# A mixture-of-experts tail: the last pass's rows placed by a 0/1 product on chip, and the first modulations split four and four

### What does this kernel compute?

```python
m = jax.nn.silu(cvec) @ w + b                  # six parts of 1024: shift, scale, gate, twice
...
gate = einsum(softmax(top_2(t @ router_w + router_b)), one_hot)
for e in range(N_EXPERTS):
    out = out + gate[:, e:e + 1] * swiglu(t, w1[e], w3[e], w2[e])
...
x = layer_norm(ALPHA * x + g2 * out, ln[2], ln[3])
```

### What does the change do?

In the last pass VectorE makes a 0/1 matrix (slot by token) from the rows' numbers. GpSimd fetches `y_rows`, the sums of the other passes, once the scatter of the pass before has landed and two slots of the weight ring are free. TensorE forms each block of the output as `ye` times the 0/1 matrix, plus the fetched rows times the identity, in one PSUM group. Blocks 0 to 3 come after the third of the four output quarters, blocks 4 to 7 after the last. The sum and the sum of squares of blocks 0 to 3 are made by GpSimd and enter the moments as one product each. One of the first modulation blocks moves from TensorE to VectorE.

```diff
-ADA, ADA_PE, ADA_FIRST = 24, 5, 3
+ADA, ADA_PE, ADA_FIRST = 24, 4, 4
...
-        ytok = utok
+        ytok = [slot(0)[:, 0:D], slot(0)[:, D:2 * D], slot(1)[:, 0:D]]
...
+        hotrow = he[:, 0:T]
...
-        SUMMED = (6, 0, 6, 0)
+        SUMMED = (6, 0, 6, 4)
+        YBANK = (0, 1, 2, 3, 5, 0, 1, 2)
...
-            scatter(n_last)
-            gp.wait_ge(S("y_added"), n_last * 16 + 32)
+            gp.wait_ge(S("y_added"), n_last * 16 + 16)
+            gp.wait_ge(S("split_lo"), n_last * MOE_TILES + MRING + 2)
             gp.sem_inc(S("pool_turn"), 1)
             for c in range(C):
-                gp.dma_start(ytok[:, c, :], y_dram[c * P:(c + 1) * P, :]).then_inc(S("zeroed"), 16)
+                gp.dma_start(ytok[c], y_dram[c * P:(c + 1) * P, :]).then_inc(S("zeroed"), 16)
             shifted(3)
+            summed(3)
             centered(3)
...
+                else:
+                    root_table()
+                    for b in range(3):
+                        square(3, b)
                 out(1)
...
-            root_table()
-            for b in range(KB):
+            square(3, 3)
+            act.wait_ge(S("y_mm"), 4 * KB)
+            for b in range(4, KB):
                 square(3, b)
...
+                if last:
+                    for c in range(C):
+                        step(V.tensor_scalar(rowc[:, c:c + 1], rowf, con("dummy")[:, 0:1], float(-P * c),
+                                             ALU.add, ALU.add))
+                        V.tensor_scalar(hotrow[:, c * P:(c + 1) * P], con("iota"), rowc[:, c:c + 1], None,
+                                        ALU.is_equal).then_inc(S("disp_ready"), 1)
                 split(it, 9)
...
-            for b in range(KB):
-                v.wait_ge(S("y_mm"), 3 * KB + 4 * (b // 4) + 4)
-                residual_in(3, b, parts)
+            layer_norm(1, 1, 3, lambda b: ps[:, YBANK[b], 0:T], lambda b: None)
             norm_steps(3)
...
             def sums(ln):
 
+                last = ln == 3
                 pe.wait_ge(S("ax_ready"), ax_count(ln, "summed", 1))
-                M.matmul(ps[:, 6, 0:T], onesm[:, :], dsum, start=True, stop=False)
-                M.matmul(ps[:, 7, 0:T], onesm[:, :], sqT[:, 0, :], start=True, stop=False)
+                d = M.matmul(ps[:, 6, 0:T], onesm[:, :], dsums[ln], start=not last, stop=last)
+                s = M.matmul(ps[:, 7, 0:T], onesm[:, :], sqT[:, 0, :], start=not last, stop=last)
...
+            def output_rows(b):
+
+                M.matmul(ps[:, YBANK[b], 0:T], ye[:, b * P:(b + 1) * P], hotrow, start=True, stop=False)
+                for c in range(C):
+                    m = M.matmul(ps[:, YBANK[b], c * P:(c + 1) * P], ytok[c][:, b * P:(b + 1) * P], ident,
+                                 start=False, stop=c == C - 1)
+                m.then_inc(S("y_mm"), 1)
...
+                    elif n == 2 and last:
+                        pe.wait_ge(S("zeroed"), 16 * (2 * C + 1))
+                        pe.wait_ge(S("ye_ready"), it * 2 + 3)
+                        pe.wait_ge(S("disp_ready"), it * C + 2 * C)
+                        for b in range(4):
+                            output_rows(b)
+                        first_mean(3)
...
-            pe.wait_ge(S("zeroed"), 16 * (2 * C + 1))
             pe.wait_ge(S("ye_ready"), n_last * 2 + 4)
-            for half in range(2):
-                for c in range(C):
-                    for j in range(4):
-                        b = 4 * half + j
-                        m = M.transpose(ps[:, C * half + c, j * P:(j + 1) * P], ytok[:, c, b * P:(b + 1) * P], ident)
-                m.then_inc(S("y_mm"), 4)
-            first_mean(3)
-            moments(3, *range(KB))
+            for b in range(4, KB):
+                if b > 4:
+                    pe.wait_ge(S("dev_ready"), 3 * DEV + b - 3)
+                output_rows(b)
+            moments(3, *range(4, KB))
+            sums(3)
```

More of the change, by code:

```diff
@@ L245, in build @@
         stdr = placed("stdr", [P, T])
-        mean2, var, meanr, dsum = (uT[:, b, :] for b in (7, 6, 5, 4))
+        mean2, var, meanr = (uT[:, b, :] for b in (7, 6, 5))
+        dsums = [uT[:, b, :] for b in (4, 4, 4, 0)]
         masks = stdr[:, 0:2 * P].rearrange("p (e t) -> p e t", e=2)
@@ L364, in build @@
         gslot = re_.take(2)
+        rowc = re_.take(C)
+        hotrow = he[:, 0:T]
         zeros = stdr[:, 2 * P:3 * P]
@@ L567, in summed @@
                     gp.wait_ge(S("dev_ready"), DEV * ln + b + 2)
-                    step(nc.gpsimd.tensor_tensor(dsum, zT[:, 0, :] if b == 1 else dsum, zT[:, b, :], ALU.add))
+                    step(nc.gpsimd.tensor_tensor(dsums[ln], zT[:, 0, :] if b == 1 else dsums[ln], zT[:, b, :],
+                                                 ALU.add))
                     gp.wait_ge(S("sq_ready"), (KB + 2) * ln + b + 1)
@@ L2054, in moments @@
                 for b in blocks:
-                    first = b == SUMMED[ln] and not SUMMED[ln]
+                    first = b == 0 or (ln, b) == (3, SUMMED[3])
+                    last = ln < 3 and b == KB - 1
                     pe.wait_ge(S("dev_ready"), DEV * ln + b + 2)
-                    m = M.matmul(ps[:, 6, 0:T], onesm[:, :], zT[:, b, :], start=first, stop=b == KB - 1)
-                    if b == KB - 1:
+                    m = M.matmul(ps[:, 6, 0:T], onesm[:, :], zT[:, b, :], start=first, stop=last)
+                    if last:
                         m.then_inc(S("mean_mm"), 1)
                     pe.wait_ge(S("sq_ready"), (KB + 2) * ln + b + 1)
-                    m = M.matmul(ps[:, 7, 0:T], onesm[:, :], sqT[:, b, :], start=first, stop=b == KB - 1)
-                    if b == KB - 1:
+                    m = M.matmul(ps[:, 7, 0:T], onesm[:, :], sqT[:, b, :], start=first, stop=last)
+                    if last:
                         m.then_inc(S("var_mm"), 1)
             def sums(ln):
+                last = ln == 3
                 pe.wait_ge(S("ax_ready"), ax_count(ln, "summed", 1))
-                M.matmul(ps[:, 6, 0:T], onesm[:, :], dsum, start=True, stop=False)
-                M.matmul(ps[:, 7, 0:T], onesm[:, :], sqT[:, 0, :], start=True, stop=False)
+                d = M.matmul(ps[:, 6, 0:T], onesm[:, :], dsums[ln], start=not last, stop=last)
+                s = M.matmul(ps[:, 7, 0:T], onesm[:, :], sqT[:, 0, :], start=not last, stop=last)
+                if last:
+                    d.then_inc(S("mean_mm"), 1)
+                    s.then_inc(S("var_mm"), 1)
             def after_block(ln, b, first):
```

### What does the profiler show before the change?

The page is one execution under the profiler, slowest core; times in us unless marked ns, Lnnn a source line. Parts: engine busy times, 40 slices in busy tenths (PEclk is TensorE's granted clock), DMA queues, the critical chain, the costliest instruction groups (busy, mean ns, idle before and its releaser), DMA issues.

```text
span 1722.1 us, 24273 instructions
## 1 busy us (share of the span) xinstructions
PE 1560.4 (91%) x8958; PEld 1411.9 (82%) x8958; DVE 1261.8 (73%) x1626; ACT 812.6 (47%) x1078; POOL 276.7 (16%) x284
## 2 busy tenths in 40 slices
PE   5999887799999979989989798599999999999983
PEld 1768775599999969986767598599999999999982
DVE  4978668578887967755676744578888888888864
ACT  1232131433332244445454623367777777777752
POOL 1201004600000120012333005201110101110002
PEclk9999898899999989999898889599999999999996
DMA  9534234155666513331121025469999999999932
GB/s 376 179 112 173 86 123 149 61 216 210 228 242 220 210 49 112 108 111 61 62 74 53 34 84 204 162 250 386 356 352 351 370 364 354 388 355 344 358 138 84
DMA packets 50479, 350.89 MB, mean 204 GB/s; under 512 B 6032, under 2 KB 6432, under 8 KB 22768
## 3 DMA queue, kind: packets, MB, share of 16 engines
q1 hardware_dynamic: 31536, 279.93, 42.3%
q0 software_dynamic: 18448, 68.56, 11.6%
q10 hardware_dynamic: 432, 1.57, 0.3%
HBM read 336.01 MB, written 14.03 MB: 203 GB/s over the span
## 4 chain that ended last, share of the span: by engine, by line
PE 75%; DVE 13%; ACT 4%; issue 3%; DMA 3%; POOL 1%; DVEq 0%; SPq 0%; ACTq 0%; POOLq 0%
PE ps L2611 28%; PE ps L2321 27%; PE ps L2107 4%; DVE arena_r L1856 2%; PE ps L2455 2%; PE ps L2130 1%; PE ps L2035 1%; DMA zT<-in_w_adav 1%; DMA arena<-in_w_ada0a 1%; ACT arena L1028 1%; PE ps L2057 1%; PE ps L2275 1%; PE ps L2061 1%; DVE arena L1816 1%; DVE stdr L1307 1%
## 5 line engine op out<-in xcount | busy, mean ns | idle before, releaser
L1856 DVE TENSOR_TENSOR arena_r<-arena,arena_r 128x2816 fp32r<-128x2816 f32 x132 | 406.0, 3090 | 59.6 <-ACT arena_r L1071 58.5
L2611 PE MATMUL ps<-arena_r,uT_r 128*128 128x352 f32 (+1 forms) x1188 | 366.3, 308 | 0.0
L1071 ACT ACTIVATE arena_r<-arena 128x2816 fp32r<-128x2816 f32 x132 | 337.3, 2556 | 43.9 <-PE ps L2611 43.9
L2611 PE MATMUL ps<-arena_r,zT_r 128*128 128x352 f32 x1408 | 346.6, 327 | 0.6 <-DVE uT_r L1948 0.6
L2321 PE MATMUL ps<-sqT_r,arena_r 128*128 128x384 f32 x963 | 259.9, 341 | 8.3 <-DVE uT_r L1585 8.3
L2611 PEld LDWEIGHTS ps<-arena_r,zT_r 128*128 128x128 f32 x1408 | 247.3, 189 | 1.0 <-DVE uT_r L1948 1.0
L2611 PEld LDWEIGHTS ps<-arena_r,uT_r 128*128 128x128 f32 x1188 | 224.1, 189 | 0.0
L2321 PEld LDWEIGHTS ps<-sqT_r,arena_r 128*128 128x128 f32 x963 | 178.4, 192 | 8.8 <-issue 8.8
L2611 PE MATMUL ps<-arena_r,spare_r 128*128 128x256 f32 x968 | 176.2, 284 | 2.9 <-DVE arena_r L1856 2.9
L2321 PE MATMUL ps<-arena_r,arena_r 128*128 128x384 f32 x848 | 159.5, 341 | 8.3 <-DVE arena_r L1763 6.1
L2321 PEld LDWEIGHTS ps<-arena_r,arena_r 128*128 128x128 f32 x848 | 150.3, 191 | 11.2 <-DVE arena_r L1763 4.4
(11 more groups left out here) (448 smaller groups left out, 2563.7 us busy)
## 6 DMA issues: line engine op xcount, KB each, us to landing
arena<-in_w_moe SPq DMA_DIRECT2D x132, 1408.0 KB, 7.7
arena<-in_w_up SPq DMA_DIRECT2D x22, 1024.0 KB, 4.9
zT<-in_w_adav POOLq DMA_DIRECT2D x32, 512.0 KB, 4.6
arena<-in_w_xbc SPq DMA_DIRECT2D x12, 1024.0 KB, 4.7
arena<-in_w_down SPq DMA_DIRECT2D x8, 1408.0 KB, 6.2
spare<-in_w_adav POOLq DMA_DIRECT2D x20, 512.0 KB, 5.2
sqT<-in_w_adav POOLq DMA_DIRECT2D x16, 512.0 KB, 3.8
arena<-in_w_z SPq DMA_DIRECT2D x8, 1024.0 KB, 4.7
```

The source lines that it names most:

```text
L1071: nc.scalar.activation(whi[s % PAIRS], slot(s % MRING), ACT.Copy) \
L1856: V.tensor_tensor(wlo[s % PAIRS], slot(s % MRING), whi[s % PAIRS].bitcast(F32), ALU.subtract) \
L2611: m = M.matmul(out, a, b, start=first and n == 0, stop=last and n == 2)
```

### What were the times without the change?

| | before |
|---|---|
| median of 3 runs, us | 1719.74 (1719.12 to 1719.84) |
| the profiled execution, us | 1723.82 |
| its span, us | 1722.1 |
| TensorE busy | 1560.4 us, 91% |
| VectorE busy | 1261.8 us, 73% |
| ScalarE busy | 812.6 us, 47% |
| GpSimd busy | 276.7 us, 16% |
| mean granted TensorE clock | 0.941 |

### What happened to the run time?

Change in run time: -0.85%.

| | before | changed |
|---|---|---|
| first comparison, median, us | 1719.43 (4 runs) | 1703.66 (1700.47 to 1708.39, 4 runs) |
| ratio, 95% interval | | 0.9915 (0.9887 to 0.9943) |
| second comparison, median, us | 1718.38 (17 runs) | 1702.16 (1700.72 to 1705.83, 6 runs) |
| ratio, 95% interval | | 0.9900 (0.9870 to 0.9931) |
| profiled execution, span | 1722.1 us | 1706.7 us |

The change made the kernel about 16 us faster, a little under 1%.

The account below looks back on a forecast made before the run. TensorE was taken to bound the start, finishing last, and the tail, standing 15.3 us for the round trip through device memory. 1719.74 - 13.7 (tail) - 3.5 (start) = about 1702.6 us, range 1699 to 1707.

Parts of the forecast that it names:

- The tail: End of the last pass: 15.3 us of TensorE standing leave the path, products and 0/1 matrix come in; 13.7 us gained.
- The start: First modulations, four blocks each on TensorE and VectorE: TensorE ends near 35.6 us instead of 39.4; 3.5 us gained.
- everything behind inherits the start's gain: After the first modulations: all later work follows on semaphores, so the 3.5 us gained there reach the end.
- The way to slower: Last pass: fetch of other passes' sums lands near 1690, holding the first four products; about 1724 us; slower given 0.03.

### Why was the prediction right, and where its sizes were off?

1702.6 us were predicted, with a range of 1699 to 1707; the changed kernel took 1703.66 us in one comparison and 1702.16 in another, about 16 us below the kernel before. That the second lies within 0.5 us of the forecast is partly luck: the gain was 16.2 us where 17.2 were forecast, and the kernel before took 1718.38 us there where the forecast started from 1719.74.

**The main cause.** TensorE no longer stands still for the last pass's way through device memory. Before, it stood from the end of the last output quarter (1675.1 us) to the first transpose (1690.4 us), 15.3 us, of which a scatter took 6.00 us and the fetch behind it 5.73. Now the fetch covers only the other passes' sums, is issued at 1649.8 us and lands some 13 us before it is needed, and the last pass's own rows never leave the chip. With the round trip put back, and with it blocks 0 to 3 taken out of the pass, the kernel took 1716.64 us beside 1717.10 for the one before (ratio 0.9997, 0.9978 to 1.0016), and the stretch from the second output quarter of the last pass to the end went from 44.8 back to 60.6 us. A kernel without the round trip, but with all eight products behind the last quarter, differs from that one in the way of the last pass's rows alone: it took 1706.47 us, 10.2 us less, and its stretch was 48.3 us.

The standing cost more than its own 15.3 us. The transposes behind it ran at a granted clock of 0.53 (1690.4 to 1695.7 us), while transposes of the same shape near 101 us in the same trace ran at 1.00 (columns: instructions, busy us and mean ns of one, idle time before):

```profile
L2678 PE MATMUL ps<-cons,sqT 128*128 128x128 f32 x24 | 5.2, 416 | 15.3 <-DMA sqT<-y_rows 15.3
L2138 PE MATMUL ps<-cons,arena 128*128 128x128 f32 x12 | 1.5, 272 | 0.0
```

At the second pace the 24 would have taken 3.0 us. The prediction took their 5.24 us as the price of the work.

**The tail: predicted 13.7 us net of the 0/1 matrix, measured 12.9.** The stretch fell from 59.0 to 44.8 us, by 14.2, and the 0/1 matrix in front of it costs 1.33 us, where 1 us was reckoned from a small operation of 0.17 us: six operations that wait for one another took 0.20 to 0.29 us each. The other 0.5 us that are missing are in two products: the first one behind the last quarter took 0.91 us and one of the moments 0.88, where 0.65 was reckoned for each. The price of a block's product, reckoned as 1.3 us, was 1.32 us. That its place within the pass matters was right as well: with all eight products behind the last quarter the stretch grew by 3.5 us, because GpSimd's work behind them (six subtractions of the early mean, then the sums) then starts about 4 us later and ends last (1.9 us), and the two products behind them then run at a lower clock (1.6 us). That only four blocks' moments and two sums remain was worth 3.6 us: with all eight blocks' moments on TensorE the stretch was 48.4 us.

**The start: predicted 3.5 us by moving one block from TensorE to VectorE, measured 3.2 us where it acts.** The first addition on the modulations moved from 39.46 to 36.26 us. The prediction's own ends for TensorE, 39.4 and 35.6 us, lie 3.8 us apart, so its 3.5 does not follow from them. What it left out behind "the bytes are the same" is when the tiles land: TensorE now waits 1.12 us for its third tile and 0.69 us for its fourth, which lands at 31.75 us, where before it ran its five without a pause.

**The step that did not hold as put: that everything behind inherits the start's gain because it follows on semaphores.** The order does follow, but the speed doesn't. All six traces with four modulation blocks on each engine have a lead of 2.8 to 4.1 us at 98 us; at 324 us they have between -0.8 and 3.4 us of it. In five of them the granted clock from 104 to 107 us is 0.50 to 0.52, the 1.2 GHz level, and in five of them sixteen products of layer 0's output projection take 7.5 to 8.3 us instead of 5.43; neither trace with five on TensorE and three on VectorE shows either. TensorE stands for 1.9 us in front of the attention scores at 103 us in the kernel before and at 100 us in the changed one: the same wait, and only the second is followed by a fall of the clock; in a second trace of the changed kernel the same wait is not. (The Trainium skill, "TensorE: Matmul & The Clock Gate", section "Part 1: The HAM clock gate", says that the throttled state is the default and that activity releases it; the falls named here do come behind waits of TensorE.) The start alone made the kernel before 3.6 us faster, with an interval of 0.5 to 6.9 us, and the whole change with five and three at the start was by the medians 12.7 us below the kernel before, with four and four 16.2. So the sum came out; how much of the 3.2 us arrives was not settled.

**The way to slower** that the prediction named, a fetch that lands late and holds the products, did not come: nothing waits for the fetch in the trace.

### What carries over to other kernels?

Where the last of many passes adds its result to sums in memory, fetch the sums of the other passes while the last one still runs, and place and add its rows on chip with a 0/1 product: here a product of 1.32 us per block replaced a scatter and a fetch that left TensorE idle for 15.3 us. Work that a slower engine must do behind the product, here GpSimd's shifts and sums, should get its input as early as possible, which is a reason to put half of the product inside the pass. A gain of 3 us early in a long program is not one until the times of many runs show it: one trace alone does not, as the same stretch of work differed by 10 us from trace to trace.

### What did the runs show of the hardware?

- The same wait of TensorE, 1.9 us, was followed by a granted clock of 1.00 in the kernel before and in one trace of the changed kernel, and of 0.50 in another trace of it. Sixteen products took 8.31 us in the changed kernel where they took 5.43 before.
- One kernel on one chip spread over 13 us (1709.87 to 1722.81 us in 25 runs of the kernel before, 0.75%), four times the 3.2 us that the start was to give. In the eight traces the stretch from 335 to 1066 us alone differs by up to 10 us.
- A wait of TensorE can cost twice: in the kernel with all products behind the last quarter it stood while GpSimd summed, and the two sums that followed took 2.94 us where they take 1.31, at a granted clock of 0.64 in that window; and in the kernel before, the 24 transposes behind the wait of 15.3 us took 5.24 us at 0.53.
